# The first block's weight pieces in another order, and what moves with them

### What does this kernel compute?

```python
proj = rms_norm(x, norm_gain) @ w_in
(q_a, k_a, v_a, g_a, q_i, k_i, w_i, c_q, c_kv, k_rope, g_b) = split(proj)
q_a, k_a = rope(rms_norm(q_a)), rope(rms_norm(k_a))          # 8 heads of 64
q_i, k_i = rope on the first 32 of 64 dims of each           # index queries, one index key
score = sum_h w_i[h] * relu(q_i[h] . k_i)                    # each query keeps its top 128 admissible keys
o_a = softmax attention of q_a, k_a, v_a over the kept keys
q_b = rms_norm(c_q) @ w_uq;  kv = rms_norm(c_kv) @ w_ukv     # expansion of the latents, 8 heads
q_b, k_b = rope(rms_norm(q_b)), rope(rms_norm([k_nope, k_rope]))
o_b = chunk-causal attention of q_b, k_b, v_b
h = x + concat(o_a * silu(g_a), o_b * silu(g_b)) @ w_out
```

### What does the change do?

The first block's pieces come in another order: the piece with the odd columns (the last latent tile, index key, index weights, rotary key), the index queries, the other latents, the expansion, the heads (keys, queries, values), and the gates last; the fourth gate piece is taken within the attention stage, after the first pair's preparations. The odd columns are projected with features on partitions and then turned, where they were projected with tokens on partitions. The five turns of index key and queries stand between the one-column sums of squares of the latents; the index pairs follow single units of the expansion from the fourth on. On VectorE the sums of the heads' squares are a function of their own, each norm has its own columns of the small tiles, and the picking rounds stand between norms and gates. In the attention loop the next pair's preparations are taken ahead of the second reciprocal.

```diff
-INDEX_AFTER = [(2, 0), (2, 0), (1, 2), (0, 2), (0, 2), (0, 2), (0, 2), (0, 2)]
+PAIRS_AFTER = (0, 0, 0, 1, 0, 1, 0, 1, 2, 1, 1, 1, 1, 1, 1, 1)
...
-            ("latents", linear(3, 8, ct_hi=10, ssv_ready=1, ssl_ready=1, ssy_ready=1, **rtok)),
-            ("index_q", linear(2, 4)),
-            ("expand", linear(3, KV_UNITS + UQ_UNITS, squared=2)),
-            ("gates", linear(4, 8, gate_ready=8, ssv_ready=2, ssl_ready=2, ssy_ready=2)),
+            ("index_q", linear(3, 8, **rtok)),
+            ("latents", linear(2, 8, ssv_ready=1, ssl_ready=1, ssy_ready=1)),
+            ("expand", linear(3, KV_UNITS + UQ_UNITS, squared=2, ssv_ready=2, ssl_ready=2, ssy_ready=2)),
             ("heads", linear(6, 12, squared=2, ssv_ready=2, ssl_ready=2, ssy_ready=2)),
+            ("gates", linear(3, 6)),
...
+    def latents(b):    # TensorE
+        feature_piece(b, 0, X)
         feature_piece(b, 1, X)
+        pe.wait_ge(m["kdup_ready"], 1)
+        wait_unit_free(b, 4)
+        for n in range(INDEX_TURNS):
+            bank = index_bank(n)
             for t in range(TT):
+                src = m.kdup[:, t, :] if n == 0 else m.q_i[:, n - 1, t, :]
+                ins = pe.transpose(bank[:, t * P:(t + 1) * P], src, m.ident[:])
...
+                ins = latent_sum(*sums[TT * n + t])
...
+                    for k in pairs_after(n):
+                        index_pair(k)
                     n += 1
-                if j:
-                    for step in index_steps(n - 1 - KV_UNITS):
-                        index_step(*step)
...
     def attn(b, ob):    # TensorE
         prep(0)
+        wait_piece(b, 0)
+        for half in range(2):
+            out = bank(("gate", 6 + half))
+            for k in range(KT):
+                ins = feature_group(b.slot("piece", 0, SLOTS), half, k, X[k], out[:])
+            ins.then_inc(m["unit_ready"], 1)
...
     def heads(b):    # ScalarE
         act.wait_ge(m["unit_taken"], b.at("unit_taken", 0))
+        eb = st["expand"]
+        small_rsqrt(eb, 0, 32)
+        small_rsqrt(eb, 1, 32)
         split_hi(b, 2)
...
-        small_rsqrt(b, 0, 32)
         split_hi(b, 5)
         take(6)
+        small_rsqrt(b, 0, 32)
         take(7)
         squares(m.q_a)
         split_hi(b, 6)
         small_rsqrt(b, 1, 32)
+        take(8)
+        take(9)
         split_hi(b, 7)
-        for u in range(8, 12):
-            take(u)
+        take(10)
+        take(11)
...
+    def expand(b):    # VectorE
+        index()
         gain_tables(m.turn_b, m.trig_b, B_ROPE // 2, (R_BQ, R_BK))
+        pick_round(0)
+        for k in range(2):
+            head_sums(b, k, m.sq_b[k], B_QK)
+        latent_norm(b, 0, m.k_b, m.turn_b[1])
+        latent_norm(b, 1, m.q_b, m.turn_b[0])
         dve.tensor_copy(m.c1[:], m.wsc[:, :, 0]).then_inc(m["qkb_ready"], 1)
...
     def heads(b):    # VectorE
-        for t in range(8, 16):
+        for t in range(1, 4):
             pick_round(t)
-        make_mask()
         for k, (x, table) in enumerate(((m.k_a, m.turn_a[1]), (m.q_a, m.turn_a[0]))):
+            head_sums(b, k, m.sq_a, A_DIM)
+            head_norm(b, k, rearranged(x, "p f t (h c) -> p (f t h) c", c=A_DIM), A_DIM)
             rope_pairs(x, 32, table[:, :, 0:64], table[:, :, 64:96], table[:, :, 96:128])
         dve.tensor_copy(m.c1[:], m.wsc[:, :, 0]).then_inc(m["qka_ready"], 1)
+        for t in range(4, 8):
+            pick_round(t)
...
+    def gates(b):    # VectorE
+        dve.wait_ge(m["unit_taken"], b.at("unit_taken", 0))
+        for u in range(6):
+            take_gate(b, u, u)
+            pick_round(8 + u)
...
     def attn(b):    # VectorE
-        dve.wait_ge(m["unit_taken"], b.at("unit_taken", 0))
+        take_prep(0)
+        pick_round(14)
+        take_gate(b, UNITS[("gate", 6)], 6)
+        pick_round(15)
+        take_gate(b, UNITS[("gate", 7)], 7)
+        make_mask()
         dve.wait_ge(m["gate_ready"], 8)
-        take_prep(0)
         for s in range(PAIRS + 3):
...
                 take_reciprocal(s, 0)
                 normalise(s)
-                take_reciprocal(s, 1)
             if s + 1 < PAIRS:
                 take_prep(s + 1)
+            if s < PAIRS:
+                take_reciprocal(s, 1)
...
-    for part in (c_kv, c_q[:, :256], rest, q_i):
+    for part in (rest, q_i, c_kv, c_q[:, :256]):
         out += column_pieces(part)
...
-    for part in (g_b, g_a, k_a, q_a, v_a):
+    for part in (k_a, q_a, v_a, g_b, g_a):
         out += column_pieces(part)
```

More of the change, by code:

```diff
@@ L120, in pair_units @@
 def pair_units():
-    order = [("prep", 0, *u) for u in pair_preps(0)]
+    order = [("prep", 0, *u) for u in pair_preps(0)] + [("gate", 6), ("gate", 7)]
     for p in range(PAIRS):
@@ L132, with pairs_after @@
 INDEX_TURNS, INDEX_PAIRS = 5, 4 * (TT - 1)
-INDEX_AFTER = [(2, 0), (2, 0), (1, 2), (0, 2), (0, 2), (0, 2), (0, 2), (0, 2)]
 KV_UNITS, UQ_UNITS = 8, 8
[L137 to L143, removed]
+PAIRS_AFTER = (0, 0, 0, 1, 0, 1, 0, 1, 2, 1, 1, 1, 1, 1, 1, 1)
+def pairs_after(unit):
+    done = sum(PAIRS_AFTER[:unit])
+    return range(done, done + PAIRS_AFTER[unit])
 TILES = KT
@@ L239, in piece_ends @@
                 ends.append(("unit_ready", b.at("unit_ready", (8, 12, 16)[j])))
+            elif name == "index_q":
+                ends.append(("unit_ready", b.at("unit_ready", (2, 4, 8)[j])))
+            elif name == "attn":
+                ends.append(("unit_ready", b.at("unit_ready", UNITS[("gate", 7)] + 1)))
             else:
@@ L249, in project_bank @@
     return m.turn[:, 512 * (unit - 2):512 * (unit - 1)] if unit in (2, 3) else m.ring[unit % 2][:]
+LATENT_TILES = ((0, 1), (2, 3, 4))
 def index_banks(m):
@@ L312, in __init__ @@
         self.tmp = self.at("tmp", [P, 2048], o + 63104)
+        self.misc_f = self.at("misc_f", [P, S], o + 65152)
         self.trig_a = self.at("trig_a", [P, TT, 96], o + 63104)
@@ L523, in turn_r, with index_q @@
         ins.then_inc(m["r_turned"], 1)
-    def latents(b):
+    def index_q(b):
         out = [m.ring[half][:] for half in range(2)]
@@ L536, in latents @@
         bias_diagonals(b)
-        feature_piece(b, 1, X)
[L538 to L550, removed]
@@ L551, in latents @@
-        ins.then_inc(m["unit_ready"], 3)
-        pe.wait_ge(m["ct_hi"], b.at("ct_hi", 10))
-        for x, tiles in enumerate(((0, 1), (2, 3, 4))):
-            for t in range(TT):
[L555 to L558, removed]
+        wait_piece(b, 1)
+        token_half(b, 1, 2, 0)
@@ new lines, in index_q, with token_half @@
+        turn_r(b)
+        token_half(b, 1, 3, 1)
+        pe.wait_ge(m["unit_taken"], b.at("unit_taken", 2))
+        for t in range(TT):
+            ins = pe.transpose(m.ring[0][:, MISC * t:MISC * (t + 1)], m.misc_f[0:MISC, t * P:(t + 1) * P],
+                               m.ident[0:MISC, 0:MISC])
+        ins.then_inc(m["unit_ready"], 2)
+        wait_piece(b, 2)
+        token_half(b, 2, 6, 0)
+        token_half(b, 2, 7, 1)
+    def token_half(b, j, unit, half):
+        wait_unit_free(b, unit)
+        out = m.ring[b.slot("unit_ready", unit, 4)]
+        for t in range(2 * half, 2 * half + 2):
+            for k in range(KT):
+                ins = token_group(b.slot("piece", j, SLOTS), t, k, out)
+        ins.then_inc(m["unit_ready"], 1)
@@ new lines, in latent_sum @@
+    def latent_sum(x, t, k):
+        tiles = LATENT_TILES[x]
+        return pe.matmul(m.ring[0][:, 4 * x + t:4 * x + t + 1], m.csq[:, k, t * P:(t + 1) * P], m.ones[:, 0:1],
+                         start=k == tiles[0], stop=k == tiles[-1])
+    def latents(b):
+        feature_piece(b, 0, X)
+        feature_piece(b, 1, X)
+        pe.wait_ge(m["kdup_ready"], 1)
+        wait_unit_free(b, 4)
+        sums = [(x, t, k) for x, tiles in enumerate(LATENT_TILES) for t in range(TT) for k in tiles]
+        for n in range(INDEX_TURNS):
+            bank = index_bank(n)
+            for t in range(TT):
+                src = m.kdup[:, t, :] if n == 0 else m.q_i[:, n - 1, t, :]
+                ins = pe.transpose(bank[:, t * P:(t + 1) * P], src, m.ident[:])
+                if t == TT - 1:
+                    ins.then_inc(m["ix_ready"], 1)
+                if n + t == 0:
+                    pe.wait_ge(m["ct_hi"], 10)
+                ins = latent_sum(*sums[TT * n + t])
+        ins.then_inc(m["unit_ready"], 4)
@@ L568, in index_bank, with index_pair @@
         return index_banks(m)[n % 4]
[L570 to L581, removed]
+    def index_pair(k):
         f, i = k // (TT - 1), 1 + k % (TT - 1)
@@ L592, in expand @@
         n = 0
-        pe.wait_ge(m["unit_taken"], st["latents"].at("unit_taken", 5))
+        pe.wait_ge(m["unit_taken"], st["latents"].at("unit_taken", 4))
         for j in range(3):
@@ L967, in tensor_program @@
         elif name == "gates":
-            for j in range(4):
+            for j in range(3):
                 feature_piece(b, j, X)
-        elif name in ("index_q", "heads"):
+        elif name == "index_q":
+            index_q(b)
```

(179 more changed lines are left out.)

6 lines of the change are left out of this document (2 added, 4 removed).

### Where does the old version spend its time?

How to read it: one execution, slowest core, us unless ns; L and a number is a source line. 1 busy time by engine, 2 the same in 40 slices (tenths; PEclk the granted TensorE clock), 3 DMA queues, 4 the chain that set the end, 5 groups by cost and what they waited for, 6 DMA issues and landing times.

```text
span 2753.9 us, 32761 instructions
## 1 busy us (share of the span) xinstructions
PE 2672.5 (97%) x13224; PEld 2149.7 (78%) x13224; DVE 1481.9 (54%) x2606; ACT 1134.4 (41%) x1556; POOL 1156.9 (42%) x864
## 2 busy tenths in 40 slices
PE   8987999999999999999999999999999999999997
PEld 7877677777888887777888886788888777788886
DVE  4599735557655135567555135575531565575522
ACT  4533834434433235654433235443332344433321
POOL 3344033335444543226445552354455332454452
PEclk9999999999999999999999999999999999999999
DMA  4224013213222331112223331223233322222232
GB/s 145 92 77 166 19 63 113 85 47 107 92 97 103 107 111 62 62 50 104 92 92 108 108 122 47 77 92 105 95 107 107 108 84 69 82 102 92 95 120 77
DMA packets 45607, 253.48 MB, mean 92 GB/s; under 512 B 4560, under 2 KB 9184, under 8 KB 17936
## 3 DMA queue, kind: packets, MB, share of 16 engines
q1 hardware_dynamic: 34656, 232.18, 24.1%
q10 hardware_dynamic: 10800, 19.20, 2.1%
HBM read 249.21 MB, written 10.55 MB: 94 GB/s over the span
## 4 chain that ended last, share of the span: by engine, by line
PE 83%; DVE 9%; ACT 3%; POOL 2%; issue 1%; DMA 1%; SPq 0%; DVEq 0%; ACTq 0%
PE ring L436 70%; PE ring L798 3%; POOL wlo L1000 2%; PE turn L803 2%; PE turn L436 1%; PE out L842 1%; PE ring L641 1%; DMA raw<-in_pieces 1%; DVE mask L1757 1%; DVE w L1754 1%; ACT whi L1049 1%; PE out L657 1%; PE out L886 1%; DVE sp L1937 1%; PE out L848 0%
## 5 line engine op out<-in xcount | busy, mean ns | idle before, releaser
L1000 POOL TENSOR_TENSOR wlo<-raw,whi 128x512 fp32r<-128x512 f32 x860 | 1156.7, 1377 | 1563.5 <-ACT whi L1049 1563.5
L436 PE MATMUL ring<-xh,whi 128*128 128x512 f32 x1880 | 752.1, 400 | 19.7 <-DVE gate L1720 9.4
L436 PE MATMUL ring<-xh,wlo 128*128 128x512 f32 x1880 | 734.8, 391 | 0.0
L436 PE MATMUL ring<-xl,whi 128*128 128x512 f32 x1880 | 734.5, 391 | 0.0
L1049 ACT ACTIVATE whi<-raw 128x2048 fp32r<-128x2048 f32 x215 | 411.4, 1914 | 430.5 <-DMA raw<-in_pieces 427.1
L436 PEld LDWEIGHTS ring<-xh,whi 128*128 128x128 f32 x1880 | 354.3, 188 | 125.6 <-issue 51.3
L436 PEld LDWEIGHTS ring<-xh,wlo 128*128 128x128 f32 x1880 | 354.2, 188 | 75.2
L436 PEld LDWEIGHTS ring<-xl,whi 128*128 128x128 f32 x1880 | 354.7, 189 | 73.0 <-issue 3.4
L2044 DVE SCALAR_TENSOR_TENSOR taps<-u,conv,taps 128x511 f32<-128x511 f32 (+1 forms) x344 | 295.9, 906 | 17.9 <-ACT taps L1442 15.6
L2058 DVE TENSOR_TENSOR u<-ring,r 128x512 f32<-128x512 f32 x168 | 114.5, 687 | 297.7 <-PE ring L436 297.7
L2034 DVE TENSOR_TENSOR h<-ring,h 128x512 f32<-128x512 f32 x72 | 49.6, 689 | 412.9 <-PE ring L724 376.4
(11 more groups left out here) (276 smaller groups left out, 3402.7 us busy)
## 6 DMA issues: line engine op xcount, KB each, us to landing
raw<-in_pieces SPq DMA_DIRECT2D x215, 1024.0 KB, 4.7
toep<-diag_store ACTq DMA_DIRECT2D x16, 512.0 KB, 3.6
diag_store<-diag_row ACTq DMA_DIRECT2D x1, 5120.0 KB, 23.5
band_store<-band_row ACTq DMA_DIRECT2D x1, 3072.0 KB, 31.3
h<-in_x SPq DMA_DIRECT2D x4, 512.0 KB, 6.5
wbias<-band_store ACTq DMA_DIRECT2D x4, 512.0 KB, 7.4
result<-h SPq DMA_DIRECT2D x8, 256.0 KB, 2.2
raw<-in_pieces SPq DMA_DIRECT2D x4, 256.0 KB, 6.7
```

Of the source, the lines that this page charges most:

```text
L436: ins = pe.matmul(out, stationary, moving, start=first and n == 0, stop=last and n == 2)
L1000: ins = pool.tensor_tensor(m.wlo[slot][:, part], m.raw[slot][:, part], m.whi[slot][:, part].bitcast(F32), ALU.subtract)
```

### How long did it take before?

| what | value |
|---|---|
| median of 3 runs | 2756.62 us |
| the profiled execution: its time, its span | 2755.73 us, 2753.9 us |
| TensorE busy | 2672.5 us (97%) |
| VectorE busy | 1481.9 us (54%) |
| ScalarE busy | 1134.4 us (41%) |
| GpSimd busy | 1156.9 us (42%) |
| mean granted TensorE clock | 0.991 |

### Did it help?

The kernel is slower: 2765.85 us (median of 7 runs, 2757.2 to 2767.25) against 2756.82 us for the kernel before (7 runs, 2755.63 to 2759.94). The profiled execution took 2765.34 us; its span is 2763.5 us, 9.6 us more than before's 2753.9 us. Busy time by engine barely moved (TensorE 2677.5 us, VectorE 1483.7, ScalarE 1133.5, GpSimd 1156.4).

A forecast was written before the change was run, and what follows sets the result against it. VectorE, not TensorE, was taken to set the end around the change. First scores at about 259 us instead of 264.45, plus 1 to 2 us from the first two pairs, made about 6 us: 2750.5 us, range 2742 to 2758.

The forecast's parts named there:

- the other side: Attention loop: the reciprocal behind the preparation holds ScalarE back in all eight pairs, 1 us each, ending near 2759 us.
- The index sums end about 5 us earlier: VectorE before the attention: index sums end near 121 to 122 us instead of 126.83, after some 28 us of ScalarE work.
- What follows on VectorE keeps its length: VectorE from index sums to first scores: 134 us or so, plus 1 to 2 us waiting; first scores at about 259 us.
- 1 to 2 us more from the first two pairs: Start of the attention: a gain of 1 to 2 us where the preparations move ahead of a reciprocal.

### Why was the prediction wrong?

The forecast was 2750.5 us, 6 us faster; the kernel takes 2765.85 us, 0.27% slower than before. The main cause is the order of VectorE's work in two places, and each costs what the first block lost in all, 5.1 us, or more.

- Six small table products now run beside GpSimd's pass over a weight piece and take 5.6 us instead of 1.1. With these alone put ahead of the index sums, where GpSimd is idle, the first norm behind the first block came at 407.87 us instead of 415.88, and the kernel took 0.9993 of the time before (0.9984 to 1.0002).
- In the attention loop the second reciprocal of a pair now stands behind the next pair's preparations. ScalarE normalises with it and was busy 19.8 of the 20 us from 320 to 340 us in the kernel before; now it waits 1.0 us a pair there, and a pair takes 10.05 us instead of 9.14. With that line alone put back the norm came at 410.83 us and the kernel took 1.0001 of the time before (0.9992 to 1.0010); with that line alone moved in the kernel before, the norm came at 416.19 us instead of 410.74 and the ratio was 1.0021 (1.0012 to 1.0030).

With both put right the norm came at 402.81 us, 7.9 us earlier than in the kernel before. So the rest of the new order is worth about 8 us at that point, and the two losses of 8.0 and 5.1 us outweigh it. The forecast had the first at nothing and the second only as the other side. Its steps:

- *The index sums end about 5 us earlier, at 121 to 122 us, because ScalarE has some 28 us of work from about 91.5 us.* The number was right, 120.98 us against 126.83, but partly by luck. From its first relu at 89.30 us to 119.80 ScalarE was busy 21.51 of 30.50 us and waited the rest for TensorE, which was busy throughout (busy us of its matmuls and weight loads, then VectorE, ScalarE and GpSimd):

```profile
89.30:119.80 30.50, 30.50 (x150) 21.01 (x150) 17.17 (x23) 21.51 (x44) 11.53 (x8) 1.00 0.23 78
```

- *What follows on VectorE keeps its length, 134 us and 1 to 2 us of waiting, so the scores start near 259 us.* This step failed; they start at 265.96 us, 1.5 us later than before. (The terms as given add up to 256 to 258 us.) The durations of the kernel before were carried over to other neighbours: the table products cost 4.5 us more beside GpSimd. The fourth gate piece inside the attention added waits of 3.3 and 1.7 us, which the sum did not have. TensorE can compute it only after VectorE has freed the ring banks of the first preparations; it idled 2.75 us for that and then ran half the first unit at a granted clock of 0.50. With the table products ahead of the index sums alone, the scores started at 261.22 us; with the fourth gate piece alone taken before the attention, at 261.06 us, but that gave only 3.1 us at the last gating of the block's attention outputs, and the kernel took 1.0013 of the time before (1.0004 to 1.0023).
- *1 to 2 us more from the first two pairs, where the preparations move ahead of a reciprocal.* They gave 2.3 us (20.85 us instead of 23.14), but not for this reason, so the size is luck: the move alone, in the kernel before, made them 0.2 us shorter. The first pair shrank from 12.03 to 8.60 us because TensorE had its scores ready while VectorE waited for the last gate unit; with the gate piece taken before the attention it took 11.76. In the later pairs the moved order costs time.
- *The other side: the reciprocal behind the preparation holds ScalarE back, 1 us a pair in all eight, and the kernel ends near 2759 us.* The mechanism was right and should have been in the sum. It acted where ScalarE has no slack: in the fourth to the seventh of the eight pairs it waited 0.6 us once and 1.0 us three times, 3.6 us in all. ScalarE waited in the first three pairs too, for 2.0 to 2.2 us, but did not set their pace: the third took 11.38 us in both kernels. The last pair has no next preparations and no wait. On top came the clock: TensorE had more idle time in these pairs, and behind them its granted clock was 0.74 from 345 to 358 us instead of 1.00, with one product at 4.54 us instead of 2.38. Together the line moves the end of the first block by 5.1 us in the changed kernel and 5.5 us in the kernel before.

About five of the forecast's six microseconds were there to be had, in these two places. With the reciprocal ahead and the tables ahead of the index sums together, the kernel took 2752.65 us against 2757.62, 0.9979 of before (0.9969 to 0.9989), and the last gating came at 353.93 us against 366.96.

Why VectorE's small products slow down beside GpSimd is told by the Trainium skill, page "SBUF — State Buffer", section "Who interferes with whom": a VectorE instruction with two inputs in SBUF contends with a GpSimd instruction that reads SBUF, and waits for it where GpSimd came first. The trace agrees: the products took about the time of one GpSimd operation (1.32 against a mean of 1.318 us in that pass) while its pass ran and 0.21 us behind it. The picking operations, with one input, took 1.48 us for three with GpSimd idle, and also beside its pass once the products had been moved away. No run here changed GpSimd's own work, so the mechanism as such was not tried.

What stays open: of the 9.6 us between the two profiled spans, 4.5 came behind the first block, where both run the same program. The changed kernel had a granted clock of 0.97 from 1200 to 1300 us where the kernel before had 1.00. Such drops appeared in every run of an edit too, the kernel with both edits among them (0.96 from 1240 to 1280 us), so they can't be laid to one part of the change. The same program moves by as much on its own: one of the seven executions of the changed kernel took 2757.2 us, at a mean granted clock of 0.990, the other six 2764.77 to 2767.25 us at 0.985 to 0.987.

### What carries over to other kernels?

Before an instruction is moved on an engine that works in order, ask who waits for each of the two that change places: a 0.17 us reciprocal that feeds the fullest engine goes ahead of work that feeds an engine with slack. When work is moved, its durations are not carried along; see what GpSimd does at the new place, and put small products with two SBUF inputs where VectorE is waiting anyway and GpSimd is idle. A unit computed inside a stage also needs free banks there, and whoever frees them may stand behind it.

### What did the runs show of the hardware?

A VectorE product of 128x64 float32 took 0.21 to 0.22 us with GpSimd idle and 1.32 us while GpSimd subtracted 128x512 tiles, six times as long. A lead grew with TensorE's clock: with the table products moved away the scores came 4.7 us earlier and the last gating 8.0 us earlier, at a granted clock of 1.00 from 260 to 280 us instead of 0.83. Waits of 1.0 us a pair on ScalarE, with TensorE busy 35.59 us instead of 37.94 of the 40 from 300 to 340 us, were followed by a clock of 0.74 instead of 1.00.
